# Projecting the keys of the first two tiles together, ahead of the halo and the values, in an eight-core streaming-encoder block

## The chip, the cores and the metric

The kernel runs on all eight NeuronCores of one Trainium2 chip, one launch. The metric is the device time of the slowest core in microseconds (us). Each core computes two 128-token tiles of the output (tile "core" and tile "15 - core" of the sequence), but needs the keys and values of all sixteen tiles, so each projects those for itself. No data passes between cores.

## The reference, cut to what matters

The input x has 2048 tokens of width 1024. One layer is computed:

```
h   = rms_norm(x, norm_mix_pre)
qa, ka, va, qd, kd, vd = split(h @ w_in)      # qa 512 wide, ka and va 128, qd, kd, vd 512 each
out_a = sliding-window attention with sinks(rope(qa), rope(ka), va)      # window 128 = 2 chunks of 64
out_b = differential attention(rope(qd), rope(kd), vd), chunk-causal, head-wise rms_norm
x   = x + rms_norm(concat(out_a, out_b) @ w_out, norm_mix_post)
h   = rms_norm(x, norm_ffn_pre)
x   = x + rms_norm((silu(h @ w_gate) * (h @ w_up)) @ w_down, norm_ffn_post)
```

Rope turns each head of 64 by half-rotation (x1 c - x2 s, x2 c + x1 s). The change concerns the projections of x by kd and vd, and of ka and va, and what follows on them up to the third tile.

## The kernel before, in words

**Products.** Each fp32 operand is split in two parts, hi (rounded by ScalarE or GpSimd) and lo (the rest, by VectorE), and a product is three matmuls: hi x hi, hi x lo, lo x hi (lines 1358 to 1360, `product`). The x tile, 128 x 128, is the loaded side, 512 columns of weights are the moving side. A projection of one tile runs over KC = 8 blocks of 128 rows.

**Tiles.** Tiles 0 and 1 are the core's own; HALO is a tile of the 64 tokens ahead of each own tile, needed for the sliding window. X_ORDER is 0, 1, HALO, 2, 3, ... 15 and X_TURN its inverse; xt_split counts split x tiles in that order. The x tiles have two buffers (xt_hi, xt_lo; tile t in buffer t % 2), so the load of tile t waits until the values of tile t - 2 are projected (line 456). The halo has buffers of its own.

**Own part.** With weight blocks streamed through a ring, TensorE projects the queries of tiles 0 and 1 (dq in banks 0 and 1, qa in banks 2 and 3), then their narrow keys and values (`own_kva(0)`, `own_kva(1)`, 256 columns), and turns the queries dq (`turn(0)`, `turn(1)`).

**Weights kept.** w_kd and w_vd (8 blocks of 128 x 512 each; KV_UNITS = 16) stay in SBUF. SyncE (SP) issues their loads; GpSimd makes wkv_hi (`hi_kvw`, line 585), VectorE wkv_lo (`lo_kvw`, line 981), counted by kvw_split. GpSimd makes all sixteen, then `lo_halo` (line 591), then the rstd of the halo, then the rope sums.

**Keys of a tile.** `project(i, 0)` puts keys in k_bank(i) and counts k_projected. `rope_parts(j)` on VectorE (lines 1009, 1011, 1013; counts rope_parted) reads the bank, multiplies by cos and sin; `rope_sum(j)` on GpSimd (line 597; rope_summed) adds the parts; `turn(j)` on TensorE (line 1403; rope_turned) transposes the sum into bank 6 or 7; `hi_k` on ScalarE (line 710) and `lo_k` on VectorE (line 1043) move it to `keys`. Job numbers j are 0, 1 for dq of slots 0 and 1, 2, 3 for qa, 4, 5, 6 for the narrow keys of tiles 0, 1 and HALO, and 7 + i (`job_of(i)`) for the keys of tile i. For jobs 2 to 6 `copy_turned` on VectorE takes the place of hi_k and lo_k. rope_parts(j) waits for rope_turned j - 1 and, from job 7 on, for rope_summed j (lines 999 to 1003). Values go from v_bank(i) to `values` by ScalarE's `copy_v` (line 724, v_copied).

**The order.** It is written out by hand for each engine. TensorE does, for tile 0: keys, values, then own_kva(2) (the halo). Tile 1: one key block, turns 2 and 3, four blocks, turns 4 and 5, three blocks, four value blocks, turns 6 and 7, four value blocks. Tile i from 2 on: four key blocks, turn of tile i - 1, four key blocks, a step of the sliding-window attention (`swa`), eight value blocks, another step. The first such step (the scores, line 1441) is behind tile 2's values. A tile's keys may only start when its bank has been read, by `rope_parted` of tile i - 2 (line 1411), and when x is split.

VectorE does: twelve lo_kvw, lo_q of both slots, four lo_kvw, rope_parts 2 to 5, the copies of turns 2 and 3, rope_parts(6), two copies, three small instructions for lambda, then tile by tile: lo_k(i - 1), rope_parts(7 + i), lo_x(i + 1). For i = 1 copy_turned(6) is ahead and lo_k(0) behind. ScalarE does, after the queries: copy_swa_v(2), then for each i: hi_k(i - 1), hi_x(i + 1), the squares for the norms, copy_v(i); at i = 1 hi_x(2), hi_k(0), squares, copy_v(1) and the exponential of lambda (line 865).

Of the functions below, the lines that matter most are the waits ahead of a projection:

```
elif v == 0:
    pe.wait_ge(rope_parted, (2, 3)[i] if i < 2 else job_of(i - 2) + 1)
    pe.wait_ge(xt_split, X_TURN[i] + 1)
```

Of the kernel before, what the change touches and what calls it, by code (L numbers as in the profile page):

```python
# [33 lines left out]
TILES = S // P  # L34
HALF = TILES // 2
KC = D // P
# [124 lines left out]
def build_program():  # L161
# [167 lines left out]
    TURN_BANK, O_BANK = 6, 7  # L329

    def k_bank(i):
        return 1 + i % 2

    def v_bank(i):
        return 3 * (i % 2) if i < TILES - 2 else (3, O_BANK)[i - (TILES - 2)]

    def turn_bank(j):
# [24 lines left out]
    def job_of(i):  # L362
        return JOBS_BEFORE + i
# [85 lines left out]
    with nc.Block() as block_:  # L449
# [115 lines left out]
        def _(pool):  # L565
# [12 lines left out]
            def x_rstd(n):  # L578
                t = X_ORDER[n]
                pool.wait_ge(squared, n + 1)  # L580
                rstd_of(rstd[:, t:t + 1], ss[:, t:t + 1], D).then_inc(rstd_ready, 1)
# [6 lines left out]
            def lo_halo():  # L588
                pool.wait_ge(xt_hi_done, X_TURN[HALO] + 1)
                pool.wait_ge(xt_split, X_TURN[HALO])  # L590
                pool.tensor_tensor(halo_lo[:, :, :], halo_raw[:, :, :], halo_hi[:, :, :].bitcast(F32), ALU.subtract)\
                    .then_inc(xt_split, 1)
# [40 lines left out]
            x_rstd(1)  # L633
            rope_sum(0)
            rope_sum(1)
            for n in range(KV_UNITS):
                hi_kvw(n)
            lo_halo()
            x_rstd(2)
            for j in range(2, JOBS_BEFORE):  # L640
                rope_sum(j)
# [21 lines left out]
        def _(act):  # L663
# [49 lines left out]
            def copy_swa_v(n):  # L713
                act.wait_ge(own_projected, 6 if n < 2 else 7)
                act.wait_ge(rstd_ready, n + 1)
                t = X_ORDER[n]
                bank, at_ = kva_place(n)
                act.activation(swa_v[:, n, :], ps[:, bank, at_ + KV:at_ + 2 * KV], ACT.Copy, scale=rstd[:, t:t + 1])\
                    .then_inc(swa_v_done, 1)
# [123 lines left out]
            q_lo_again(0)  # L843
            q_lo_again(1)
            copy_swa_v(2)
            for i in range(TILES):
                if i >= 2:
                    hi_k(i - 1)
                if 1 <= i < TILES - 1:
                    hi_x(i + 1)  # L850
                for what, s, g in swa_steps(i, 0):
                    if what == "scores":
                        swa_exp(s, g)
                    elif what == "turns":
                        swa_copy(s, g)
                if i == 1:
                    hi_k(0)
                for n in squares_beside(i):
                    square(n)
                if i < TILES - 2:  # L860
                    copy_v(i)
                if i == 1:

                    act.wait_ge(lam_step, 3)
                    act.activation(lam_dot[:, :], lam_dot[:, :], ACT.Exp).then_inc(lam_step, 1)
                for what, s, g in swa_steps(i, 1):
                    if what == "scores":
                        swa_exp(s, g)
                    elif what == "turns":
                        swa_copy(s, g)  # L870
# [85 lines left out]
        def _(dve):  # L956
# [21 lines left out]
            def lo_kvw(n):  # L978
                v, c = divmod(n, KC)
                dve.wait_ge(kvw_hi_done, n + 1)  # L980
                dve.scalar_tensor_tensor(wkv_lo[:, v, c, :], wkv_raw[:, v, c, :], g_mix_col[:, c:c + 1],  # L981
                                         wkv_hi[:, v, c, :].bitcast(F32), ALU.mult, ALU.subtract).then_inc(kvw_split, 1)
# [47 lines left out]
            def copy_turned(j):  # L1030
                dve.wait_ge(rope_turned, j + 1)
                if j < 4:
                    dve.tensor_copy(swa_qt[:, :, j - 2, :], ps[:, turn_bank(j), :].rearrange("p (a n) -> p a n", n=P))\
                        .then_inc(turned_read, 1)
                else:
                    dve.tensor_copy(swa_kt[:, j - 4, :], ps[:, turn_bank(j), 0:P]).then_inc(turned_read, 1)
# [172 lines left out]
            rope_parts(1)  # L1209
            for u in range(2 * KC, OWN_UNITS):  # L1210
                lo_own(u)
            for n in range(KC + 4):
                lo_kvw(n)
            lo_q(0)
            lo_q(1)
            for n in range(KC + 4, KV_UNITS):
                lo_kvw(n)
            for j in range(2, 4):
                rope_parts(j)
            rope_parts(4)  # L1220
            rope_parts(5)
            copy_turned(2)
            copy_turned(3)
            rope_parts(6)
            copy_turned(4)
            copy_turned(5)

            dve.wait_ge(consts_loaded, 16 * CONSTS)
            dve.tensor_tensor(lam_prod[:, 0, :], lam_in[:, 0, :], lam_in[:, 1, :], ALU.mult).then_inc(lam_step, 1)
# [4 lines left out]
            for i in range(TILES):  # L1234
                if i == 2:
                    dve.wait_ge(lam_step, 4)
                    dve.scalar_tensor_tensor(neg_lam[:, :], lam_dot[:, 1:2], LAMBDA_INIT, lam_dot[:, 0:1],
                                             ALU.subtract, ALU.subtract).then_inc(lam_step, 1)
                if i >= 2:
                    lo_k(i - 1)  # L1240
                if i == 1:
                    copy_turned(6)
                if i == TILES - 1:
                    top_of(0, *first[0])
                elif i == TILES - 2:
                    lo_x(i + 1)
                rope_parts(job_of(i))
                if 1 <= i < TILES - 2:
                    lo_x(i + 1)
                for what, s, g in swa_steps(i, 0):  # L1250
                    if what == "scores":
                        swa_top_of(s, g)
                    elif what == "out":
                        swa_out_of(s)
                if i == 1:
                    lo_k(0)
                for what, s, g in swa_steps(i, 1):
                    if what == "scores":
                        swa_top_of(s, g)
                    elif what == "out":  # L1260
                        swa_out_of(s)
# [93 lines left out]
        def _(pe):  # L1355
# [41 lines left out]
            def turn(j):  # L1397
                width = job_source(j)[1] * HD
                pe.wait_ge(rope_summed, j + 1)
                if j >= 2:  # L1400
                    pe.wait_ge(turned_read, j - 1)
                for a in range(width // P):
                    last = pe.transpose(ps[:, turn_bank(j), a * P:(a + 1) * P], rope_c[:, j % 2, a * P:(a + 1) * P], ident[:, :])  # L1403
                last.then_inc(rope_turned, 1)

            def project(i, v, first=0, end=KC):

                if first > 0:
                    pass
                elif v == 0:  # L1410
                    pe.wait_ge(rope_parted, (2, 3)[i] if i < 2 else job_of(i - 2) + 1)
                    pe.wait_ge(xt_split, X_TURN[i] + 1)
                elif i < 2:
                    pe.wait_ge(rope_parted, (1, 4)[i])
                elif i == TILES - 2:
                    pe.wait_ge(v_copied, i)
                elif i == TILES - 1:
                    pe.wait_ge(turned_read, job_of(i - 1) + 1)
                else:
                    pe.wait_ge(v_copied, i - 1)  # L1420
                hi, lo = split_of(i)
                bank = (k_bank, v_bank)[v](i)
                for c in range(first, end):
                    if i == 0:
                        pe.wait_ge(kvw_split, KC * v + c + 1)
                    last = product(ps[:, bank, :], hi[:, c, :], lo[:, c, :], wkv_hi[:, v, c, :], wkv_lo[:, v, c, :],
                                   c == 0, c == KC - 1)
                if end == KC:
                    last.then_inc((k_projected, v_projected)[v], 1)

            def swa_score(s, g):
                if s == 0 and g == 0:
# [186 lines left out]
            turn(0)  # L1619
            turn(1)  # L1620
            own_kva(1)
            for i in range(TILES - 2):
                if i == 1:
                    project(i, 0, 0, 1)
                    turn(2)
                    turn(3)
                    project(i, 0, 1, KC // 2 + 1)
                    turn(4)
                    turn(5)
                    project(i, 0, KC // 2 + 1, KC)  # L1630
                else:
                    project(i, 0, 0, KC // 2)
                    if i >= 2:
                        turn(job_of(i - 1))
                    project(i, 0, KC // 2, KC)
                swa(i, 0)
                project(i, 1, 0, KC // 2)
                if i == 1:
                    turn(6)
                    turn(job_of(0))  # L1640
                project(i, 1, KC // 2, KC)
                swa(i, 1)
                if i == 0:
                    own_kva(2)

            last, end, first, second = TILES - 2, TILES - 1, units_of(0), units_of(1)
            project(last, 0, 0, KC // 2)
# [175 lines left out]
```

## Time and profile before

| | |
|---|---|
| runs shown, us | 544.87, 545.58 (median), 565.8 |
| profiled execution: span of the slowest core (core 6) | 542.4 us; the cores have 540.3 to 542.4 |
| what lies around the span | the page gives no separate time of its own execution; the median is 3.2 us above its span |
| TensorE (PE) busy | 521.0 us, 96% |
| VectorE (DVE), ScalarE (ACT), GpSimd (POOL) busy | 57%, 48%, 17% |
| HBM read | 69.83 MB, 131 GB/s over the span |

Times in the profile count from the first instruction of the core. A timeline row gives the start, the duration, engine, line, instruction, result<-operands, shapes, and in brackets how long the engine had been idle before it and what released it. Ends of matmuls are modelled, and consecutive matmuls overlap, so starts are what to compare. Times run over the whole span; the change lies in its first sixth, 41 to 91 us.

### The profile page before, as it was taken

To read this page: it belongs to the slowest core of one execution; us is meant where nothing else is said; L and a number is where in the kernel's file an instruction comes from. 1 tells how busy PE (TensorE), PEld (TensorE's weight loads), DVE (VectorE), ACT (ScalarE), POOL (GpSimd) and SP (SyncE) were. 2 spreads that over 40 slices of the span, in tenths; PEclk is the share of its full clock that TensorE was granted. 3 is DMA by queue.
4 is the path that set the end of the run, shared out by engine and by line. 5 is a ranking of instruction groups with operands and counts; after the bars stand their busy time and mean duration, and the time that the engine had idled before them with its cause. 6 is when DMAs were issued, how large, how long until landed. Compare 5 with 4: busy or idle time off the path is not lost.

```text
span 542.4 us, 8526 instructions; the slowest of 8 cores (540.3 to 542.4 us)
## 1 busy us (share of the span) xinstructions
PE 521.0 (96%) x2572; PEld 428.1 (79%) x2579; DVE 311.2 (57%) x495; ACT 260.5 (48%) x477; POOL 94.2 (17%) x125
## 2 busy tenths in 40 slices
PE   7997899999999999999899999999999999999995
PEld 6784778888888888887587878878888888888884
DVE  3689665535624234436777885866555675458414
ACT  4673234562461232222677676756628265147421
POOL 1059442242131111210001332100000000000001
PEclk9999799999999999999999999999999999999998
DMA  7996234252330211110200059829787767667612
GB/s 182 316 303 206 77 129 133 86 146 69 122 112 5 76 55 45 44 44 1 77 1 2 2 138 298 215 78 265 245 195 181 191 177 189 187 182 182 193 39 77
DMA packets 36612, 71.42 MB, mean 132 GB/s; under 512 B 4181, under 2 KB 7765, under 8 KB 36570
## 3 DMA queue, kind: packets, MB, share of 16 engines
q1 hardware_dynamic: 36570, 70.89, 45.7%
q8 instruction: 22, 0.36, 0.3%
q14 instruction: 20, 0.16, 0.1%
HBM read 69.83 MB, written 1.05 MB: 131 GB/s over the span
## 4 chain that ended last, share of the span: by engine, by line
PE 83%; DVE 5%; DMA 5%; issue 3%; ACT 1%; SPq 1%; DVEq 0%; POOL 0%; POOLq 0%; ACTq 0%
PE ps L1358 23%; PE ps L1360 23%; PE ps L1359 23%; PE ps L1499 4%; PE ps L1526 3%; DMA own_raw<-w_dq 2%; DVE wkv_lo L981 2%; PE ps L1510 1%; PE ps L1403 1%; DMA wkv_raw<-w_kd 1%; DMA ring_raw<-w_gu 1%; PE ps L1464 1%; PE ps L1441 1%; PE ps L1595 1%; PE ps L1497 1%
## 5 line engine op out<-in xcount | busy, mean ns | idle before, releaser
L1358 PE MATMUL ps<-wkv_hi,xt_hi 128*128 128x512 f32 x256 | 104.2, 407 | 4.8 <-DVE wkv_lo L981 4.8
L1360 PE MATMUL ps<-wkv_hi,xt_lo 128*128 128x512 f32 x256 | 101.1, 395 | 0.0
L1359 PE MATMUL ps<-wkv_lo,xt_hi 128*128 128x512 f32 x256 | 100.7, 393 | 0.0
L1147 DVE SCALAR_TENSOR_TENSOR ring_lo<-ring_raw,columns,ring_hi 128x512 fp32r<-128x512 f32 x96 | 66.7, 749 | 14.2 <-ACT ring_hi L787 14.2
L1358 PE MATMUL ps<-ring_hi,h_hi 128*128 128x512 f32 x176 | 69.2, 393 | 1.2 <-DVE ring_lo L1147 1.2
L1043 DVE TENSOR_TENSOR keys<-ps,keys 64x512 fp32r<-64x512 f32 x32 | 22.1, 690 | 82.7 <-ACT keys L710 82.4
L1360 PE MATMUL ps<-ring_hi,h_lo 128*128 128x512 f32 x176 | 68.5, 389 | 0.0
L1359 PE MATMUL ps<-ring_lo,h_hi 128*128 128x512 f32 x176 | 68.5, 389 | 0.0
L787 ACT ACTIVATE ring_hi<-ring_raw,columns 128x512 fp32r<-128x512 f32 x96 | 62.7, 723 | 11.6 <-DMA ring_raw<-w_gu 11.0
L1358 PEld LDWEIGHTS ps<-wkv_hi,xt_hi 128*128 128x128 f32 x256 | 48.6, 190 | 17.3 <-issue 7.9
L1360 PEld LDWEIGHTS ps<-wkv_hi,xt_lo 128*128 128x128 f32 x256 | 48.6, 190 | 10.8
L1359 PEld LDWEIGHTS ps<-wkv_lo,xt_hi 128*128 128x128 f32 x256 | 48.8, 190 | 9.1
L597 POOL TENSOR_TENSOR rope_c<-rope_c,rope_s 128x512 f32<-128x512 f32 (+1 forms) x19 | 33.8, 1780 | 126.0 <-DVE rope_s L1013 119.7
L724 ACT ACTIVATE values<-ps,rstd 128x512 f32<-128x512 f32 x16 | 11.0, 686 | 61.4 <-PE ps L1360 61.4
L1358 PEld LDWEIGHTS ps<-ring_hi,h_hi 128*128 128x128 f32 x176 | 33.0, 188 | 8.7 <-issue 2.2
L1360 PEld LDWEIGHTS ps<-ring_hi,h_lo 128*128 128x128 f32 x176 | 33.0, 188 | 6.9
L1359 PEld LDWEIGHTS ps<-ring_lo,h_hi 128*128 128x128 f32 x176 | 33.1, 188 | 6.7
L1145 DVE TENSOR_TENSOR ring_lo<-ring_raw,ring_hi 128x512 fp32r<-128x512 f32 x48 | 30.7, 687 | 10.8 <-ACT ring_hi L785 10.6
L710 ACT ACTIVATE keys<-ps 64x512 fp32r<-64x512 f32 x32 | 19.0, 592 | 34.5 <-PE ps L1403 34.4
L1358 PE MATMUL ps<-ring_hi,gt_hi 128*128 128x512 f32 x88 | 34.4, 391 | 0.0
L1360 PE MATMUL ps<-ring_hi,gt_lo 128*128 128x512 f32 x88 | 34.3, 389 | 0.0
L1359 PE MATMUL ps<-ring_lo,gt_hi 128*128 128x512 f32 x88 | 34.2, 389 | 0.0
(166 smaller groups left out, 879.4 us busy)
## 6 DMA issues: line engine op xcount, KB each, us to landing
ring_raw<-w_gu SPq DMA_DIRECT2D x88, 256.0 KB, 4.2
ring_raw<-w_down SPq DMA_DIRECT2D x44, 256.0 KB, 3.8
xn_sb<-xn SPq DMA_DIRECT2D x17, 512.0 KB, 6.2
xt_raw<-xt SPq DMA_DIRECT2D x14, 512.0 KB, 3.6
ring_raw<-w_out SPq DMA_DIRECT2D x12, 256.0 KB, 7.9
own_raw<-w_dq SPq DMA_DIRECT2D x8, 256.0 KB, 9.6
own_raw<-w_qa SPq DMA_DIRECT2D x8, 256.0 KB, 10.4
wkv_raw<-w_kd SPq DMA_DIRECT2D x8, 256.0 KB, 8.2
```

The lines of the kernel that those rows point to most:

```text
L597: pool.tensor_tensor(rope_c[:, j % 2, 0:width], rope_c[:, j % 2, 0:width], swapped_of(j)[:, 0:width], ALU.add)\
L710: last = act.activation(keys[0:HD, POS[i], e::2, :], src[e * HD:(e + 1) * HD], ACT.Copy)
L724: act.activation(values[:, POS[i], :], ps[:, v_bank(i), :], ACT.Copy, scale=rstd[:, i:i + 1])\
L787: act.activation(hi, raw, ACT.Copy, scale=gain).then_inc(tail_hi_done, 1)
L1043: last = dve.tensor_tensor(keys[HD:P, POS[i], e::2, :], src[e * HD:(e + 1) * HD], keys[0:HD, POS[i], e::2, :].bitcast(F32), ALU.subtract)
L1145: dve.tensor_tensor(lo, raw, hi.bitcast(F32), ALU.subtract).then_inc(tail_split, 1)
L1147: dve.scalar_tensor_tensor(lo, raw, gain, hi.bitcast(F32), ALU.mult, ALU.subtract).then_inc(tail_split, 1)
L1358: pe.matmul(to, a_hi, b_hi, start=first, stop=False)
L1359: pe.matmul(to, a_hi, b_lo, start=False, stop=False)
L1360: return pe.matmul(to, a_lo, b_hi, start=False, stop=last)
L1499: last = pe.matmul(ps[:, b + n, :].rearrange("p (a n) -> p a n", n=P), qs[:, s, a, 2 * head + m, :], keys[:, pos:pos + 4, 2 * head + m, :] ...
L1526: last = pe.matmul(ps[:, O_BANK, 0:VD], at[:, group % 3, a, :], values[:, tile + a, head * VD:(head + 1) * VD], start=(tile + a == 0), sto ...
```

## The change

TensorE: after own_kva(1), a new loop `project_keys_together` takes each of the eight key blocks with tile 0 (bank 1) and with tile 1 (now bank 0), then own_kva(2), then the values of tile 0 (now bank 2), four value blocks of tile 1, turns 2 and 3, the other four, turns 4 and 5; tile 2 follows, with turn 6 in the middle of its keys, turn 7 (tile 0's keys) at their end, and turn 8 (tile 1's keys) in the middle of its values. The waits of the projections follow the new banks. GpSimd makes lo_halo after eight weight blocks instead of sixteen. VectorE makes eight lo_kvw, rope_parts(2) and (3), eight lo_kvw, lo_q; lo_x(2) is between the copies of turns 2, 3 and rope_parts(6), and rope_parts(7) comes before copy_turned(6) and the lambda instructions. ScalarE splits x tile 2 (hi_x(2)) before the loop over tiles.

```diff
     def k_bank(i):
-        return 1 + i % 2
+        return 1 + i % 2 if i != 1 else 0
     def v_bank(i):
+        if i == 0:
+            return 2
         return 3 * (i % 2) if i < TILES - 2 else (3, O_BANK)[i - (TILES - 2)]
...
-            for n in range(KV_UNITS):
+            for n in range(KC):
                 hi_kvw(n)
             lo_halo()
+            for n in range(KC, KV_UNITS):
+                hi_kvw(n)
             x_rstd(2)
...
             copy_swa_v(2)
+            hi_x(2)
             for i in range(TILES):
                 if i >= 2:
                     hi_k(i - 1)
-                if 1 <= i < TILES - 1:
+                if 2 <= i < TILES - 1:
                     hi_x(i + 1)
...
-            for n in range(KC + 4):
+            for n in range(KC):
+                lo_kvw(n)
+            rope_parts(2)
+            rope_parts(3)
+            for n in range(KC, KV_UNITS):
                 lo_kvw(n)
             lo_q(0)
             lo_q(1)
-            for n in range(KC + 4, KV_UNITS):
-                lo_kvw(n)
-            for j in range(2, 4):
-                rope_parts(j)
             rope_parts(4)
             rope_parts(5)
             copy_turned(2)
             copy_turned(3)
+            lo_x(2)
             rope_parts(6)
             copy_turned(4)
             copy_turned(5)
+            rope_parts(job_of(0))
+            copy_turned(6)
...
-                if i == 1:
-                    copy_turned(6)
...
-                rope_parts(job_of(i))
-                if 1 <= i < TILES - 2:
+                if i >= 1:
+                    rope_parts(job_of(i))
+                if 2 <= i < TILES - 2:
                     lo_x(i + 1)
...
                 elif v == 0:
-                    pe.wait_ge(rope_parted, (2, 3)[i] if i < 2 else job_of(i - 2) + 1)
+                    pe.wait_ge(rope_parted, job_of(i - 2) + 1)
                     pe.wait_ge(xt_split, X_TURN[i] + 1)
+                    if i == 3:
+                        pe.wait_ge(v_copied, 1)
                 elif i < 2:
-                    pe.wait_ge(rope_parted, (1, 4)[i])
+                    pe.wait_ge(rope_parted, (3, 4)[i])
+                elif i == 2:
+                    pe.wait_ge(rope_parted, job_of(1) + 1)
...
+            def project_keys_together():
+
+                pe.wait_ge(rope_parted, 2)
+                pe.wait_ge(xt_split, 2)
+                for c in range(KC):
+                    pe.wait_ge(kvw_split, c + 1)
+                    for i in range(2):
+                        last = product(ps[:, k_bank(i), :], xt_hi[:, i, c, :], xt_lo[:, i, c, :], wkv_hi[:, 0, c, :],
+                                       wkv_lo[:, 0, c, :], c == 0, c == KC - 1)
+                        if c == KC - 1:
+                            last.then_inc(k_projected, 1)
...
             own_kva(1)
-            for i in range(TILES - 2):
-                if i == 1:
-                    project(i, 0, 0, 1)
-                    turn(2)
-                    turn(3)
-                    project(i, 0, 1, KC // 2 + 1)
-                    turn(4)
-                    turn(5)
-                    project(i, 0, KC // 2 + 1, KC)
+            project_keys_together()
+            own_kva(2)
+            project(0, 1)
+            project(1, 1, 0, KC // 2)
+            turn(2)
+            turn(3)
+            project(1, 1, KC // 2, KC)
+            turn(4)
+            turn(5)
+            for i in range(2, TILES - 2):
+                project(i, 0, 0, KC // 2)
+                if i == 2:
+                    turn(6)
                 else:
-                    project(i, 0, 0, KC // 2)
-                    if i >= 2:
-                        turn(job_of(i - 1))
-                    project(i, 0, KC // 2, KC)
+                    turn(job_of(i - 1))
+                project(i, 0, KC // 2, KC)
+                if i == 2:
+                    turn(job_of(0))
                 swa(i, 0)
                 project(i, 1, 0, KC // 2)
-                if i == 1:
-                    turn(6)
-                    turn(job_of(0))
+                if i == 2:
+                    turn(job_of(1))
                 project(i, 1, KC // 2, KC)
                 swa(i, 1)
-                if i == 0:
-                    own_kva(2)
```

## Rows read from the trace of the kernel before

**Rows 1.** The page, part 1: busy time of each engine
```profile
PE 521.0 (96%) x2572; PEld 428.1 (79%) x2579; DVE 311.2 (57%) x495; ACT 260.5 (48%) x477; POOL 94.2 (17%) x125
```

**Rows 2.** Timeline of PE, core 6, 41 to 66 us
```profile
41.16 0.40 PE L1358 MATMUL ps<-wkv_hi,xt_hi 128*128 128x512 f32 x1
...
55.95 0.77 PE L1358 MATMUL ps<-wkv_hi,xt_hi 128*128 128x512 f32 x1 [3.83 <-DVE wkv_lo L981]
...
61.84 0.28 PE L1358 MATMUL ps<-own_hi,halo_hi 128*128 128x256 f32 x1
...
64.36 0.40 PE L1358 MATMUL ps<-wkv_hi,xt_hi 128*128 128x512 f32 x1
...
65.06 1.03 PE L1403 MATMUL ps<-ident,rope_c 128*128 128x128 f32 x8
```

**Rows 3.** Windows, core 6: stretch, length, PE busy (instructions), granted clock, DMA share, GB/s
```profile
56.00:57.00 1.00, 1.00 (x3) 0.50 0.07 16
```

**Rows 4.** Timeline of PE, core 0, the same two places
```profile
54.95 0.47 PE L1358 MATMUL ps<-wkv_hi,xt_hi 128*128 128x512 f32 x1 [3.82 <-DVE wkv_lo L981]
...
62.95 1.03 PE L1403 MATMUL ps<-ident,rope_c 128*128 128x128 f32 x8
```

**Rows 5.** Timeline of PE, core 6, 68 to 91 us
```profile
68.67 0.38 PE L1403 MATMUL ps<-ident,rope_c 128*128 128x128 f32 x2
...
74.38 0.63 PE L1403 MATMUL ps<-ident,rope_c 128*128 128x128 f32 x4 [0.41 <-DVE swa_kt L1036]
74.76 0.48 PE L1358 MATMUL ps<-wkv_hi,xt_hi 128*128 128x512 f32 x1
...
80.33 0.60 PE L1403 MATMUL ps<-ident,rope_c 128*128 128x128 f32 x4
...
89.07 1.71 PE L1441 MATMUL ps<-swa_kt,swa_qt 64*128 64x128 f32 x16
90.71 0.50 PE L1358 MATMUL ps<-wkv_hi,xt_hi 128*128 128x512 f32 x1
```

**Rows 6.** Timeline of DVE, core 6, 20 to 56 us
```profile
38.93 12.12 DVE L981 SCALAR_TENSOR_TENSOR wkv_lo<-wkv_raw,columns,wkv_hi 128x512 fp32r<-128x512 f32 x11 [0.67 <-POOL wkv_hi L585]
```

**Rows 7.** Timeline of POOL, core 6, 37 to 78 us
```profile
37.58 15.36 POOL L585 TENSOR_SCALAR wkv_hi<-wkv_raw,columns 128x512 fp32r<-128x512 f32 x15 [0.17 <-DMA wkv_raw<-w_kd]
52.91 2.35 POOL L591 TENSOR_TENSOR halo_lo<-halo_raw,halo_hi 128x1024 fp32r<-128x1024 f32 x1
...
59.50 1.29 POOL L597 TENSOR_TENSOR rope_c<-rope_c,rope_s 128x512 f32<-128x512 f32 x1 [2.63 <-DVE rope_s L1013]
...
70.00 0.46 POOL L597 TENSOR_TENSOR rope_c<-rope_c,rope_s 128x128 f32<-128x128 f32 x1 [2.19 <-DVE rope_s L1013]
...
76.13 2.14 POOL L597 TENSOR_TENSOR rope_c<-rope_c,rope_s 128x512 f32<-128x512 f32 x1 [1.02 <-DVE rope_s L1013]
```

**Rows 8.** Timeline of DVE, core 6, 65 to 83 us
```profile
65.83 0.35 DVE L1009 SCALAR_TENSOR_TENSOR rope_c<-ps,rstd,rope_sb 128x128 f32<-128x128 f32 x1 [5.03 <-PE ps L1403]
...
67.12 1.28 DVE L1033 COPY swa_qt<-ps 128x512 f32<-128x512 f32 x2
...
74.45 0.75 DVE L1009 SCALAR_TENSOR_TENSOR rope_c<-ps,rstd,rope_sb 128x512 f32<-128x512 f32 x1
...
75.90 1.22 DVE L963 TENSOR_TENSOR xt_lo<-xt_raw,xt_hi 128x1024 fp32r<-128x1024 f32 x1
...
82.32 1.39 DVE L1043 TENSOR_TENSOR keys<-ps,keys 64x512 fp32r<-64x512 f32 x2 [2.67 <-ACT keys L710]
```

**Rows 9.** Timeline of ACT, core 6, 75 to 80 us
```profile
75.11 1.20 ACT L710 ACTIVATE keys<-ps 64x512 fp32r<-64x512 f32 x2 [7.50 <-PE ps L1403]
...
79.20 0.19 ACT L865 ACTIVATE lam_dot<-lam_dot 128x2 f32<-128x2 f32 x1
```

**Rows 10.** The loads of x, whole span: what the tile view says of their time to landing
```profile
DMA to landing us min/median/max: 3.2/4.0/8.8
```

## The prediction

> **What bounds the kernel now.** I read the page's share of busy time first. TensorE is busy for 96% of the span [rows 1], so the time is TensorE's work, its few waits and the clock at which it runs; another engine counts only where TensorE waits for it. Next came TensorE's own timeline through the stage that the diff touches. A "product" below is the three 128x512 matmuls of one weight block and one x tile: eight take 80.33 - 74.76 = 5.57 us [rows 5], 0.69 us each where nothing waits. The key products of tile 0 begin at 41.16 us. Eight products later it should be 46.7; instead twelve products are spread up to about 52, then TensorE idles 3.83 us for wkv_lo, and starts again at 55.95 [rows 2]. The windows view shows what the idleness also did: the granted clock was 0.50 afterwards, the lower level of 1.2 GHz [rows 3]. From 55.95 to the turns at 65.06 five products and tile HALO's 24 matmuls ran: 9.11 us [rows 2]. At full clock these are 5 x 0.69 + 24 x 0.12 = 6.3 us (21 matmuls in 64.36 - 61.84 = 2.52 us [rows 2]); the low clock cost core 6 2.8 us. The same stretch took core 0 62.95 - 54.95 = 8.00 us [rows 4], a cost of 1.7 us. That pair bounds what a wait of nearly 4 us costs on top of itself.
>
> Why does TensorE wait there? VectorE makes wkv_lo at 12.12 / 11 = 1.10 us a block [rows 6], beside GpSimd's wkv_hi at 15.36 / 15 = 1.02 us [rows 7]. One tile's product eats a block in 0.69 us. Two tiles' products eat one in 1.38 us, which is slower than the supply.
>
> **The change, part by part.** All of it is counted on core 6, the slowest, against its 542.4 us span; the median of the runs shown, 545.58 us, is 3.2 us above that, and I keep the 3.2.
>
> 1. *Keys together.* Sixteen products from 41.16. Block n (n from 1) is ready at about 38.93 + 0.7 + 1.10(n - 1) and wanted at 41.16 + 1.38n: no stall. End 52.2.
>
> 2. *Halo keys and values.* They wait for halo_lo, which GpSimd now makes after eight blocks instead of sixteen: 37.58 + 7 x 1.02 = 44.7, plus 2.35 [rows 7] = 47.1, five before it is wanted. 24 x 0.12 = 2.9: end 55.1.
>
> 3. *Values.* VectorE finishes its eighth key block near 47.8 (halo_lo is beside it), then does the two moved rope_parts, 1.45 us each (75.90 - 74.45 [rows 8]), to 50.7, then eight blocks. At 1.10 each throughout, the last is ready at 59.5; TensorE wants it at 55.1 + 7 x 0.69 = 59.9. The price is 0 to 1.7 us (the upper end if each block takes as long as one of a pair 10% slower, or sits behind two rope sums of up to 2.14 us [rows 7]); I take 0, since GpSimd is free of its own blocks some 4 us before and VectorE then speeds up. lo_q now comes after these blocks and ends near 62.4, still before the turns.
>
> Which engine slows which can be read in GpSimd's rope sums: 1.29 us beside rope_parts (one input from PSUM), 2.14 us beside xt_lo (two from SBUF) [rows 7]. The Trainium skill, SBUF — State Buffer, section "Who interferes with whom", has that as a rule: a VectorE instruction with at most one SBUF input doesn't contend with GpSimd, one with two SBUF inputs does against a reading GpSimd operation. By that rule, the trace agrees, the two rope_parts put ahead of the value blocks let GpSimd run ahead and part 3 is 0; if they did contend it would be the upper 1.7.
>
> 4. *Turns 2 and 3* come after 16 + 12 products and the halo: T = 41.16 + 28 x 0.69 + 2.9 = 63.4, against 65.06 now. Turn 4 follows 3.61 us later as today (68.67 - 65.06 [rows 2, 5], four products between in both), turn 5 ends by T + 3.75 = 67.1.
>
> 5. *Project(2) is next at once.* Today eleven products (the rest of tile 1) stand between turn 5 and tile 2; now none. But k_bank(2) is bank 1, where tile 0's keys wait for rope_parts(7). So the wait for rope_parted 8, long satisfied today, becomes the path. VectorE's chain from T: first rope op of job 4 at T + 0.77, the two jobs and two copies end at T + 3.34 (67.12 + 1.28 - 65.06 [rows 2, 8]); lo_x(2) 1.22, to T + 4.55; rope_parts(6) 0.65 (two such in 67.12 - 65.83 = 1.29), to T + 5.2; GpSimd's sum of it, which rope_parts(7) waits for (rope_summed 7), 0.15 + 0.46 [rows 7], to T + 5.8; rope_parts(7) 0.1 + 1.45 and its tail, to T + 7.45; TensorE 0.13 later: R = T + 7.6 = 71.0. **TensorE idles 71.0 - 67.1 = 3.85 us**, as long as the wait removed. lo_x(2) itself isn't late: its load starts when tile 0's values end (60.7), lands about 4.0 later [rows 10], and ScalarE has its hi part before T + 3.3.
>
> 6. *The clock after it.* The removed wait cost 1.7 to 2.8 us by the low clock. This one is as long but comes after a dense stretch instead of one with gaps, so it could also cost 0. The slowest of eight cores sets the time, so I take 2.8.
>
> 7. *From R on.* Four products, turn 6, four products, turn 7 at R + 5.65 = 76.6 at full clock. rope_parts(8), after copy_turned(6) and three lambda instructions (1 us), ends about when project(2, 1) wants bank 0: 0 to 0.2 us, taken as 0.1 and lost in rounding. In SP's queue the load of x tile 3 stands behind that of rope table 3, which waits for rope_parts(7): it goes out at 71.0 and lands about 75, while lo_x(3) wants it after 82; cost 0. The new places of the banks (tile 0's values in bank 2, tile 1's keys in bank 0) ask for rope_parted 3, 4 and 9 and one copied value; the first two and the last are met microseconds ahead, 9 is the 0 to 0.2 above.
>
> 8. *A second wait, for lo_x(3).* Its rope_parts(9) is behind lo_k(1), that behind hi_k(1). ScalarE does hi_k(0) and two squares, copy_v and the lambda exp first: 79.20 + 0.19 - 74.38 = 5.0 us after turn 7 starts [rows 5, 9]. Then hi_k(1) 1.20 + 0.1, lo_k(1) 1.39, rope_parts(9) 1.45, lo_x(3) 1.22, 0.13 to TensorE [rows 8, 9]: 10.5. TensorE gets there after turn 7 (0.38), eight products (5.5), turn 8 (0.35) and the first scores (90.71 - 89.07 = 1.64, +0.1): 8.0. **Wait 2.5 us.** Today turn 8 stands before tile 2's last four key products and all its value products, so this chain is hidden; the move of turn 8 to the middle of the values takes the cover away. Project(3) starts at 76.6 + 10.5 = 87.1, against 90.71 now [rows 5]. From here the order is the same as before, and what VectorE has open (the first two tops) is what it has open today.
>
> **Sum.** Old stalls removed: 3.83, the six short gaps and low clock, 0.41 at turn 7 [rows 5]: with the two new waits set to nothing, project(3) would start at 87.1 - 3.85 - 2.5 = 80.8, a gain of 9.9. With the waits it is 90.71 - 87.1 = 3.6. Less 2.8 for the clock after the first wait: **0.8 us faster, 545.58 - 0.8 = 544.8 us**. I cost what comes after tile 3 at nothing: TensorE's order there is unchanged.
>
> **Rivals.**
> - *No new waits* (the change does all that it says): gain 9.9, 535.7 us. For it: parts 1 to 4 are all covered by rows. Against it: the wait for rope_parted 8 is in the code, and the chain behind turn 4 alone (rope_parts(6) 0.65, its sum 0.6, rope_parts(7) 1.55, to TensorE 0.13) is 2.9 us with no work of TensorE beside it.
> - *First wait, clock stays up*: gain 3.6, 542.0 us. For it: the engine was dense for 25 us before. Against it: the wait is as long as the one after which both cores shown lost 1.7 us or more.
> - *Slower: the clock falls a second time* after the wait of 2.5 us at project(3). The price is again 1.7 to 2.8, in tile 3; it decides the sign once it is above 0.8. Time 546.5 to 547.6, say 547.0. For it: eight cores each get a throw, and the slowest counts. Against it: 2.5 us is a third shorter than any wait for which the rows show a low clock.
> - *Value blocks late* (part 3 at 1.7, one place: VectorE's eighth value block): 544.8 + 1.7 = 546.5 us.
>
> **Chances.** Forecast 0.50; no new waits 0.06; clock stays up 0.14; clock falls twice 0.22; value blocks late 0.08. The range leaves out the first rival and holds the others, the time of the highest of them with 0.2 above it and of the lowest with 1.5 below (each wait of steps 5 and 8 could be some 0.7 shorter): 540.5 to 547.8 us. It spans both signs, and the forecast's own range is 543.7 to 545.9 (the clock's 1.7 in place of 2.8 below; 1.1 us above for pieces taken at their least). About 2%, 11 us, is what a measurement of this kernel can tell from no change. Only the no-wait case comes near the line at 534.7, so faster 0.03, within 2% 0.95, slower 0.02.
>
> **What would show it.** Right: no idle TensorE between 41 and 67; turns 2 and 3 near 63.4; an idle TensorE of 3.5 to 4.2 us before the first product of tile 2, with wkv blocks long ready and rope_s of line 1013 as its releaser; clock 0.50 in the windows after it; a second wait of 2 to 3 us before tile 3, released by xt_lo; tile 3 starting at 89 to 91. Wrong: tile 2 starting within a microsecond of turn 5 (step 5 falls), tile 3 starting before 86 (steps 5 or 8), gaps within the values of tile 0 (step 3), or any stage after tile 3 with a changed length.

## The result, and the profile after

The changed kernel took 1.0042 times the time of the kernel before (95% interval 1.0023 to 1.0061): 0.4% slower, some 2.3 us of 545. Its six runs have a median of 547.81 us (546.22 to 560.94) against 545.07; two of them, and one of before, are disturbed runs that the ratio leaves out. The profiled execution itself took 548.12 us, span 546.0.

The page's first part, of the slowest core (core 3), answers to [rows 1]:

```profile
PE 520.3 (95%) x2579; PEld 428.8 (79%) x2579; DVE 311.5 (57%) x495; ACT 259.7 (48%) x477; POOL 93.6 (17%) x125
```

TensorE's work is the same; its share of the span is a point less. So look at where it waits. Timeline of PE, core 6, the core of [rows 2, 5], 39 to 95 us:

```profile
39.80 0.40 PE L1365 MATMUL ps<-wkv_hi,xt_hi 128*128 128x512 f32 x1
...
50.71 0.28 PE L1365 MATMUL ps<-own_hi,halo_hi 128*128 128x256 f32 x1
...
53.58 0.40 PE L1365 MATMUL ps<-wkv_hi,xt_hi 128*128 128x512 f32 x1
...
61.99 1.03 PE L1410 MATMUL ps<-ident,rope_c 128*128 128x128 f32 x8
...
65.61 0.38 PE L1410 MATMUL ps<-ident,rope_c 128*128 128x128 f32 x2
69.60 0.77 PE L1365 MATMUL ps<-wkv_hi,xt_hi 128*128 128x512 f32 x1 [3.61 <-DVE rope_s L1018]
...
78.15 0.60 PE L1410 MATMUL ps<-ident,rope_c 128*128 128x128 f32 x4
...
84.64 1.71 PE L1464 MATMUL ps<-swa_kt,swa_qt 64*128 64x128 f32 x16
88.69 0.47 PE L1365 MATMUL ps<-wkv_hi,xt_hi 128*128 128x512 f32 x1 [2.34 <-DVE xt_lo L968]
...
93.11 0.60 PE L1410 MATMUL ps<-ident,rope_c 128*128 128x128 f32 x4
```

The first part of the timeline is what the change promises: the sixteen key products take 50.71 - 39.80 = 10.9 us without a gap, the halo and the values follow, and turn 2 comes 22.2 us after the first key product, against 65.06 - 41.16 = 23.9 [rows 2]. Then TensorE idles 3.61 us for rope_parts of tile 0's keys, and 2.34 us for xt_lo of tile 3. The waits are there on all eight cores: 3.58 to 4.18 us and 2.29 to 2.34 us. After both the clock is down, on all eight. Windows of core 6 (stretch, length, busy time of PE, its weight loads, DVE, ACT and POOL, granted clock, DMA share, GB/s), which answer to [rows 3]:

```profile
72.00:73.00 1.00, 1.00 (x4) 0.81 (x3) 0.00 (x0) 0.00 (x0) 0.00 (x0) 0.50 0.52 188
...
80.00:81.00 1.00, 1.00 (x6) 0.82 (x5) 0.84 (x2) 1.00 (x3) 0.00 (x0) 1.00 0.00 0
...
91.00:92.00 1.00, 1.00 (x4) 0.81 (x3) 0.79 (x3) 0.54 (x3) 0.49 (x1) 0.50 0.96 385
94.00:95.00 1.00, 1.00 (x6) 0.82 (x5) 0.00 (x0) 0.99 (x3) 0.00 (x0) 1.00 0.00 0
```

The second 0.50 is what the forecast left out. From tile 3's start to its turn are 93.11 - 88.69 = 4.42 us here. Before, the same turn came 93.58 - 90.71 = 2.87 us after tile 3's start [rows 5]; PE's timeline of the kernel before, core 6:

```profile
93.58 0.60 PE L1403 MATMUL ps<-ident,rope_c 128*128 128x128 f32 x4
```

One measure serves for all kernels below: the **opening stretch**, from a core's first key product to the first product after the second pair of scores (the start of tile 3's values), where all orders have done the same work. On core 6 that is 57.3 us before and 58.2 after; the median of the eight cores goes from 56.8 to 58.0. What comes behind the stretch takes what it took: 444.3 us in the median against 444.0. Core 3, the slowest of the profiled execution, has a stretch of 60.1 us after. TensorE's timeline of core 3 shows that it has two more gaps:

```profile
59.31 0.47 PE L1365 MATMUL ps<-wkv_hi,xt_hi 128*128 128x512 f32 x1 [0.72 <-DVE wkv_lo L986]
...
61.00 0.47 PE L1365 MATMUL ps<-wkv_hi,xt_hi 128*128 128x512 f32 x1 [0.76 <-DVE wkv_lo L986]
```

### The profile page after: what moved, and what is told of

It is laid out like the page before. It is cut to its first block, busy times and chain, and to the rows that moved or that the text cites. A ratio compares the mean times of both kernels' runs of the same rounds, so it can differ in the third digit from the quotient of the medians.

```text
span 546.0 us, 8532 instructions; the slowest of 8 cores (540.8 to 546.0 us)
## 1 busy us (share of the span) xinstructions
PE 520.3 (95%) x2579; PEld 428.8 (79%) x2579; DVE 311.5 (57%) x495; ACT 259.7 (48%) x477; POOL 93.6 (17%) x125
## 4 chain that ended last, share of the span: by engine, by line
PE 80%; DMA 6%; DVE 5%; issue 4%; ACT 3%; SPq 1%; DVEq 0%; POOL 0%; POOLq 0%; ACTq 0%
PE ps L1365 22%; PE ps L1367 22%; PE ps L1366 22%; PE ps L1522 3%; PE ps L1549 3%; DVE wkv_lo L986 2%; DMA own_raw<-w_qa 2%; DMA ring_raw<-w_out 2%; DMA wkv_raw<-w_kd 2%; PE ps L1533 1%; PE ps L1410 1%; PE ps L1487 1%; PE ps L1464 1%; PE ps L1520 1%; DMA xt_raw<-xt 1%
## 5 line engine op out<-in xcount | busy, mean ns | idle before, releaser
L1367 PEld LDWEIGHTS ps<-wkv_hi,xt_lo 128*128 128x128 f32 x256 | 49.1, 192 | 10.9
L789 ACT ACTIVATE ring_hi<-ring_raw 128x512 fp32r<-128x512 f32 x48 | 27.7, 633 | 14.2 <-DMA ring_raw<-w_down 12.5
## 6 DMA issues: line engine op xcount, KB each, us to landing
own_raw<-w_qa SPq DMA_DIRECT2D x8, 256.0 KB, 10.5
```

The source lines that it names most:

```text
L789: act.activation(hi, raw, ACT.Copy).then_inc(tail_hi_done, 1)
L1367: return pe.matmul(to, a_lo, b_hi, start=False, stop=last)
```

## The experiments

Ten kernels, and the changed kernel once more, each timed against the kernel before on the same chip. All start from the changed kernel. They ran in three groups on three chips (the first: both waits filled, the bank, x tile 3 early, e5; the second: the first wait filled, e6, e7, e8; the third: e9, e10, e11), so kernels of different groups are compared through their ratios. Numbers e1 to e11 name the runs; the diffs are excerpts.

**Filled waits (e2).** Theory A: the loss is two waits, each with a low clock behind it. The filler, 34 transposes of the identity into bank 4 ahead of tile 2 and 20 into bank 2 ahead of tile 3, keeps TensorE busy without shortening a wait.

```diff
+            pe.wait_ge(rope_parted, 6)
+            fill(4, 34)
             for i in range(2, TILES - 2):
+                if i == 3:
+                    pe.wait_ge(v_copied, 1)
+                    fill(2, 20)
                 project(i, 0, 0, KC // 2)
```

> TensorE's two new waits are filled with transposes of a constant (34 ahead of tile 2's keys, 20 ahead of tile 3's) into a bank that nobody reads; nothing else differs from the changed kernel. Theory A (the cost is two waits, each followed by a stretch at the lower clock, as on all eight cores of the changed kernel): the waits stay, the granted clock stays 1.00 at both places, and the time falls by the 1.7 to 2.8 us after the first wait and by 1.5 to 1.7 us after the second: 3.5 to 4.5 us below the changed kernel, 2 us below the kernel before (ratio 0.996). Rival B (the slowest core is set by late value blocks, and the waits and the clock are the same on all cores and cancel against before): less than 1 us is gained, ratio 1.002 to 1.004. Rival C (the clock falls by itself after the denser start, whatever TensorE does in the wait): no gain, ratio 1.004.

Measured: 0.993 (0.990 to 0.996). Median opening stretch 54.3 us, 3.8 below the changed kernel's. PE's timeline of core 6 and two of its windows:

```profile
65.20 3.88 PE L1444 MATMUL ps<-ident 128*128 128x128 f32 x34
...
82.82 2.40 PE L1444 MATMUL ps<-ident 128*128 128x128 f32 x20
```

```profile
72.00:73.00 1.00, 1.00 (x6) 0.83 (x6) 0.68 (x4) 0.00 (x0) 0.00 (x0) 1.00 0.08 29
...
86.00:87.00 1.00, 1.00 (x6) 0.82 (x5) 0.79 (x5) 0.00 (x0) 0.77 (x3) 1.00 0.91 254
```

The waits are as long as they were, only full; the clock is 1.00 behind both, on all eight cores. With useless work added, the kernel is faster than before. Rivals B and C fall. The median stretch gained what theory A expected (3.5 to 4.5 us); the ratio fell by more, 1.1% or some 6 us against the changed kernel's, with an interval 3 us wide. Where the rest comes from isn't shown.

**The first filled alone (e1)** (the filler ahead of tile 3 left out).

> Only the first wait (ahead of tile 2's keys) is filled with 34 transposes of a constant; tile 3's wait stays empty. If the low clock after each wait is a cost of its own and they add up (filling both gained 1.1% over the changed kernel), this keeps the clock at 1.00 after the first wait and at 0.50 for 3.4 us after the second, and lands 1.5 to 2 us above the kernel with both filled: ratio to before 0.996 to 0.998. Rival (filling the first alone decides, the second drop comes only because of the first): no low clock at tile 3 either, ratio 0.993.

Measured: 0.998 (0.997 to 0.999), median stretch 55.2 us. Windows of core 6:

```profile
72.00:73.00 1.00, 1.00 (x7) 0.80 (x6) 0.00 (x0) 0.00 (x0) 0.76 (x3) 1.00 0.74 124
...
90.00:91.00 1.00, 1.00 (x4) 0.81 (x3) 0.59 (x4) 0.11 (x1) 0.00 (x0) 0.50 0.87 340
```

The second fall doesn't need the first. It is there on six of eight cores; cores 0 and 2 keep 1.00 after the same wait, and that gives the price of this fall within one kernel. PE's timeline of core 6, where the clock fell, from tile 3's start to its turn, then of core 0, where it didn't:

```profile
87.02 0.47 PE L1365 MATMUL ps<-wkv_hi,xt_hi 128*128 128x512 f32 x1 [2.30 <-DVE xt_lo L968]
...
91.44 0.60 PE L1410 MATMUL ps<-ident,rope_c 128*128 128x128 f32 x4
```

```profile
86.25 0.47 PE L1365 MATMUL ps<-wkv_hi,xt_hi 128*128 128x512 f32 x1 [2.30 <-ACT values L728]
...
89.07 0.60 PE L1410 MATMUL ps<-ident,rope_c 128*128 128x128 f32 x4
```

These are 4.42 and 2.82 us: the fall cost 1.6 us here, and filling it as well took the ratio from 0.998 to 0.993. The two costs add up.

**Tile 2's keys in another bank (e3).** They go to bank 2, which is free once tile 0's values are copied, and that copy is made earlier.

```diff
-        return 1 + i % 2 if i != 1 else 0
+        return (1, 0, 2)[i] if i < 3 else 1 + i % 2
...
-                    pe.wait_ge(rope_parted, job_of(i - 2) + 1)
+                    if i == 2:
+                        pe.wait_ge(v_copied, 1)
+                    else:
+                        pe.wait_ge(rope_parted, job_of(2 if i == 3 else i - 2) + 1)
...
             copy_swa_v(2)
+            copy_v(0)
             hi_x(2)
```

> The changed kernel with tile 2's keys in bank 2 (free once tile 0's values are copied) instead of bank 1, so that they no longer wait for rope_parts of tile 0's keys; tile 3's keys stay in bank 2. Theory A: the first wait shrinks from 3.6 to about 1 us (lo_x(2) is next), the clock stays up there, tile 3's wait stays 2.3 us with its low clock. Gain over the changed kernel 2.6 + 1.7 to 2.8 = 4.3 to 5.4 us: ratio to before 0.994 to 0.996. Rival B (late value blocks): under 1 us, 1.003.

Measured: 0.991 (0.988 to 0.994), median stretch 52.0 us. PE's timeline of core 0:

```profile
68.60 0.47 PE L1366 MATMUL ps<-wkv_hi,xt_hi 128*128 128x512 f32 x1 [1.28 <-DVE xt_lo L969]
75.17 0.47 PE L1366 MATMUL ps<-wkv_hi,xt_hi 128*128 128x512 f32 x1 [0.28 <-DVE rope_s L1019]
84.69 0.74 PE L1366 MATMUL ps<-wkv_hi,xt_hi 128*128 128x512 f32 x1 [1.66 <-DVE xt_lo L969]
```

What held tile 2 was the bank, and next late is lo_x(2), 0.6 to 1.3 us. At tile 3 the wait shrank as well, to 1.7 us, where 2.3 was expected: a short wait of TensorE for rope_s, hidden until now, delays turn 8 by half a microsecond (3.7 us after turn 7 on core 0, 3.2 on core 6 of the changed kernel), and the chain behind turn 7 has that time more. Still the clock fell there on six cores of eight. The ratio came out below the 0.994 to 0.996 expected.

**x tile 3 split early (e4).**

```diff
                 if i == 1:
                     hi_k(0)
-                for n in squares_beside(i):
+                    hi_x(3)
+                for n in (squares_beside(1) + squares_beside(2) if i == 2 else () if i == 1 else squares_beside(i)):
                     square(n)
...
                 if i == 1:
                     lo_k(0)
+                    lo_x(3)
```

> The changed kernel with the split of x tile 3 (hi on ScalarE, lo on VectorE) done right after tile 0's keys are stored, in time in which both engines idle, and two squares moved behind hi_k(1). Theory A: the second wait (2.3 us) goes and its low clock (1.5 us) too; the first wait and its low clock stay. Gain over the changed kernel about 3.5 to 4 us, ratio to before 0.996 to 0.998. Rival B: under 1 us. A rival on the second wait (it is not lo_x but the bank or the scores that end last): the wait stays over 1.5 us.

Measured: 1.002 (1.000 to 1.004) where 0.996 to 0.998 was expected, not told from the changed kernel's by its interval; median stretch 54.6 us, but up to 57.6. The wait at tile 3 is gone on every core, so the rival on it falls; what was gained was in part lost again at the next, second pair of scores, where TensorE waited 0.4 to 2.3 us on all eight cores. PE's timeline of core 4, and below it ACT's:

```profile
70.40 0.77 PE L1367 MATMUL ps<-wkv_hi,xt_hi 128*128 128x512 f32 x1 [3.95 <-DVE rope_s L1019]
94.99 2.76 PE L1466 MATMUL ps<-swa_kt,swa_qt 64*128 64x128 f32 x16 [2.10 <-ACT swa_probs L739]
```

```profile
88.74 1.06 ACT L694 ACTIVATE junk<-xn_sb 128x1024 bf16<-128x1024 f32 x1 [2.83 <-DMA xn_sb<-xn]
92.07 1.06 ACT L694 ACTIVATE junk<-xn_sb 128x1024 bf16<-128x1024 f32 x1 [2.18 <-DMA xn_sb<-xn]
```

My edit had put two squares behind hi_k(1); the loads of the next xn wait for squares, ScalarE then stood 2.8 and 2.2 us in front of data not landed, and the exponentials of the scores stood behind it. The next kernel (e6, its diff against e4) tests that by moving the two squares to where ScalarE idles:

```diff
                 if i == 1:
+                    square(4)
+                    square(5)
                     hi_k(0)
                     hi_x(3)
-                for n in (squares_beside(1) + squares_beside(2) if i == 2 else () if i == 1 else squares_beside(i)):
+                for n in () if i == 1 else squares_beside(i):
                     square(n)
```

> The changed kernel with x tile 3 split early as in e4_split_early, but squares 4 and 5 taken ahead of hi_k(0), in ScalarE's idle time, instead of behind hi_k(1). e4's trace showed that its gain at tile 3 (2.3 us of wait and the low clock gone) was given back at the third pair of scores, which waited up to 2.3 us for swa_probs behind squares whose xn had not landed. If that is the cause: no wait there, ratio to before 0.994 to 0.997 (first wait and its low clock stay). Rival (the scores are late because the tops are late on VectorE): the wait for swa_probs stays, ratio 1.002.

Measured: 0.994 (0.992 to 0.996), as expected, median stretch 52.8 us. No core waits at the scores in question (the second pair of the whole run). Between 60 and 99 us core 4 has one wait left:

```profile
70.77 0.77 PE L1369 MATMUL ps<-wkv_hi,xt_hi 128*128 128x512 f32 x1 [3.61 <-DVE rope_s L1021]
```

**Both edits together** (the other bank and the early split), first with the squares behind hi_k(1) (e5), then with them ahead of hi_k(0) (e7).

> The two edits together (tile 2's keys in bank 2, x tile 3 split early). Theory A: both waits go but for 1 us, no low clock between 60 and 95 us: gain over the changed kernel 8 to 9.5 us, over the kernel before 6 to 7 us, ratio 0.987 to 0.989. If the gains were limited by something later (the stage after tile 3 or the tail), less than the sum of the two edits alone would show, and the stretch from tile 3 to the end would be longer than before.

> Tile 2's keys in bank 2, x tile 3 split early, squares 4 and 5 ahead of hi_k(0). All cores then should look like the fastest core of e5_both (532.4 us span) in the stretch to tile 3: no low clock after 12 us, waits of 0.6 us before tile 2 and under 0.6 us behind. Ratio to before 0.983 to 0.987, 8 us below before. Rival (late value blocks set the slowest core): 0.988 to 0.990.

Measured: 0.994 (0.991 to 0.997) and 0.991 (0.989 to 0.994); median stretches 50.5 and 49.2 us. Both missed the expected ratio, though the median core did what was expected. Theory A explains the median core, not the slowest: in e5 the scores' wait was 2 us on two cores; in e7 three cores had stretches of 51.3 to 52.1 us. Two cores of each also took 1.4 to 3.5 us more than the median behind the stretch; in e5 the low clock after the scores' wait runs on there, in e7 TensorE waits 1.8 and 1.5 us near 316 us.

**Late value blocks.** rope_parts(3) moved behind the value blocks, on top of e7 (e8) and, alone, in the changed kernel (e10); the changed kernel ran again beside the latter (e11).

```diff
             rope_parts(2)
-            rope_parts(3)
             for n in range(KC, KV_UNITS):
                 lo_kvw(n)
+            rope_parts(3)
```

> e7_both_squares with rope_parts of job 3 behind the eight value blocks instead of ahead of them, so that each value block's lo part is ready 1.45 us sooner. If late value blocks cost the slowest core its 1.5 us (two gaps of 0.7 on core 3 of the changed kernel), those gaps go, and the time falls by 0 to 1 us against e7. Rival (they are late because of GpSimd's hi parts or the loads): the gaps stay and nothing is gained.

> The changed kernel with one line moved: rope_parts of job 3 behind the value blocks. The two waits and their low clock stay. If late value blocks are part of what the change costs on the slowest core, the time falls by 0.5 to 1.5 us against the changed kernel (ratio to before 1.001 to 1.003, against the changed kernel's on the same chip). Rival (they only cost cores that are not the slowest): no difference.

> The changed kernel once more, beside the two others on the same chip. All theories: ratio to before 1.002 to 1.006, both waits on every core (3.6 and 2.3 us), a low clock after each on most cores.

Measured: e8 0.991 (0.989 to 0.993), the same as e7; e10 1.0023 (1.0007 to 1.0039) beside e11 1.0034 (1.0016 to 1.0051). The gaps for wkv_lo among the values are on two cores of the changed kernel, three of e11 and one of e7. Over the nine kernels and reruns with rope_parts(3) ahead of the value blocks they are on 22 of 72 cores; over e8, e9 and e10, which have it behind, on none of 24. So VectorE's order decides whether they come. What they cost in time isn't settled: the intervals of e10 and e11 overlap. The second run of the changed kernel confirms its ratio.

**What still held single cores.** In e8, core 0 (stretch 51.9 us): PE's timeline, then ACT's.

```profile
83.34 0.77 PE L1370 MATMUL ps<-wkv_hi,xt_hi 128*128 128x512 f32 x1 [1.81 <-DVE rope_s L1022]
```

```profile
77.03 1.06 ACT L674 ACTIVATE xt_hi<-xt_raw 128x1024 fp32r<-128x1024 f32 x1 [2.36 <-DMA xt_raw<-xt]
```

x tile 3 had landed late there. On every core its load is queued behind the rope table's; on core 0 it went out at 70.34 us and took 6.6 us to land, on core 1, which had no such wait, 69.97 and 3.9. Tile 3's keys in bank 2 wait for all that follows its split on VectorE. Both were removed at once, so the next run doesn't tell them apart (e9, its diff against e8):

```diff
-        return (1, 0, 2)[i] if i < 3 else 1 + i % 2
+        return (1, 0, 2, 1)[i] if i < 4 else 1 + i % 2
...
-                        pe.wait_ge(rope_parted, job_of(2 if i == 3 else i - 2) + 1)
+                        pe.wait_ge(rope_parted, job_of({3: 1, 4: 3}.get(i, i - 2)) + 1)
...
-                if i + 2 < TILES:
+                if i + 2 < TILES and i != 1:
                     load_xt(i + 2)
...
+                if i == 0:
+                    load_xt(3)
                 if i + 2 < TILES:
                     load_rope(X_TURN[i + 2])
```

> e8_rope3_later with tile 3's keys in bank 1 (read long ago) instead of bank 2, tile 4's in bank 1, and with the load of x tile 3 issued ahead of the load of the rope table, which waits for rope_parts of tile 0's keys. In e7 and e8 three cores in eight still waited 1.4 to 1.8 us at tile 3, for rope_parts of tile 2, because x tile 3 had landed late and with it came lo_x(3) and lo_k(1). If that is what sets the slowest core: no wait over 0.8 us and no low clock between 12 us and the end on any core, spans 531 to 535 us, ratio to before 0.982 to 0.986. Rival (the slowest core is set by what differs between cores ahead of 41 us, the loads of the weights): as e8, 0.990.

Measured: **0.9867 (0.984 to 0.990), 7.3 us faster than before and 9.5 faster than the changed kernel**; spans 530.9 to 535.3 us, median stretch 48.8 us, at most 49.4. The slowest core, 7, has two waits left between 39 and 95 us:

```profile
68.38 0.47 PE L1372 MATMUL ps<-wkv_hi,xt_hi 128*128 128x512 f32 x1 [1.00 <-DVE xt_lo L974]
74.95 0.47 PE L1372 MATMUL ps<-wkv_hi,xt_hi 128*128 128x512 f32 x1 [0.29 <-DVE rope_s L1024]
```

The ratio is a hair above the 0.982 to 0.986 expected, which its interval holds. The waits ahead of tile 2 are 0.6 to 1.3 us, over 0.8 on four cores where none was expected to be. The clock stays at 1.00 on all eight cores from 17 us to the last 4 us of the span.

The opening stretch of all kernels, the median of the eight cores and the longest:

| kernel | ratio to before | median stretch, us | longest, us |
|---|---|---|---|
| before | 1 | 56.8 | 57.5 |
| changed (and again, e11) | 1.0042 (1.0034) | 58.0 (58.2) | 60.1 (60.3) |
| changed, late value blocks mended (e10) | 1.0023 | 57.2 | 58.4 |
| first wait filled (e1) | 0.998 | 55.2 | 56.6 |
| both filled (e2) | 0.993 | 54.3 | 55.4 |
| other bank for tile 2 (e3) | 0.991 | 52.0 | 53.6 |
| x tile 3 early (e4) | 1.002 | 54.6 | 57.6 |
| x tile 3 early, squares mended (e6) | 0.994 | 52.8 | 53.8 |
| both (e5) | 0.994 | 50.5 | 52.9 |
| both, squares mended (e7) | 0.991 | 49.2 | 52.1 |
| the same, late value blocks mended (e8) | 0.991 | 49.0 | 51.9 |
| all, no waits (e9) | 0.987 | 48.8 | 49.4 |

## Why the prediction was wrong

The forecast was 544.8 us, a gain of 0.8; the kernel lost 2.3. Its sign was wrong. The mechanism was the third rival's ("the clock falls a second time"), given 0.22, with 547.0 us. The forecast had both waits right; what it missed stands in part 8 and, on some cores, in part 3.

- *Parts 1 and 2* (keys together, halo) held: no gap, 10.9 us for sixteen products (11.0 expected), 2.87 for the halo (2.9).
- *Part 3* (values) missed in its price on the core that counts. The prediction let VectorE speed up once GpSimd had finished its own blocks. On core 6 it did so for two blocks only: four blocks took 4.19 us (49.34 to 53.53), the next two 1.33, and the last two, beside GpSimd's rope sums, 3.48. The eight took 9.00 us, 1.13 each, no less than the 1.10 worked out. The sums took 1.44 and 1.74 us, against 1.29 beside rope_parts. Timeline of DVE, core 6; what the view of line 986 says of the same blocks (shortest, median and longest in ns); timeline of POOL:

```profile
49.34 9.00 DVE L986 SCALAR_TENSOR_TENSOR wkv_lo<-wkv_raw,columns,wkv_hi 128x512 fp32r<-128x512 f32 x8
```

```profile
L986 DVE SCALAR_TENSOR_TENSOR wkv_lo<-wkv_raw,columns,wkv_hi x8: 740/1176/1779, 49.3 to 56.6; 128x512 fp32r<-128x512 f32 x8
```

```profile
54.65 1.44 POOL L599 TENSOR_TENSOR rope_c<-rope_c,rope_s 128x512 f32<-128x512 f32 x1
56.05 1.74 POOL L599 TENSOR_TENSOR rope_c<-rope_c,rope_s_own 128x512 f32<-128x512 f32 x1
```

  On core 6 that still sufficed; on core 3, whose value blocks began 2.5 us later, it gave the two gaps, 1.5 us, within the 0 to 1.7 stated. The prediction was worked out on one core, and the slowest of eight sets the time (though core 3 isn't the slowest in every run). The rule cited there, from the Trainium skill, SBUF — State Buffer, "Who interferes with whom", holds in this trace: the moved rope_parts took 1.45 us each beside GpSimd, as alone. The inference from it to a price of 0 was what failed, since the rope sums, too, read SBUF against blocks with two SBUF inputs.
- *Parts 4 and 5* held nearly to the hundredth: turn 2 at 22.2 us after the start (22.2 worked out); from turn 5's end, counted as in the prediction (turn 2 plus 3.75, 65.75), to tile 2 are 69.60 - 65.75 = 3.85 us of idleness (3.85 worked out), released by rope_s.
- *Part 6*, 1.7 to 2.8 for the clock after the first wait: core 6 needed 78.15 - 69.60 = 8.55 us to turn 7 where 5.65 were worked out, 2.9 us more. Over the eight cores it was 1.5 to 1.6 us on three and 2.5 to 2.9 on five, and it was lost on all of them. The rival "clock stays up" is out: behind this wait it was at 0.50 on all eight.
- *Part 8*: turn 7 to tile 3, 10.54 us (10.5 worked out), with a wait of 2.34 us (2.5 worked out). Up to there core 6 stood 0.66 us better than before: 88.69 - 39.80 = 48.89 against 90.71 - 41.16 = 49.55, nearly the 0.8 forecast. (The median core stood 0.4 better: core 6 had one of the dearer falls before, so the removed cost was taken high.) **The step that failed is what stands behind it.** The prediction priced the second wait at its length and the clock at nothing, for "2.5 us is a third shorter than any wait for which the rows show a low clock". That no row showed it was no evidence; the trace of before has no wait of that length in this part. The clock fell on all eight cores; that cost 1.5 us on seven of them and 2.7 us on core 7, and on core 6 it turns a gain of 0.66 us into a loss of 0.9. The two fillers show it by experiment: filling the second wait as well took the ratio from 0.998 to 0.993, and within e1 the two cores without this fall were 1.4 to 1.6 us quicker there than the six others.
- *The no-wait rival* said 9.9 us of gain, 535.7 us. It was wrong of this change, but its size was nearly right of the idea: with the waits removed 7.3 us came, with waits of 0.6 to 1.3 us left.

The range, 540.5 to 547.8, ended just short of the median of 547.81 us; the ratio on 545.07 us gives 547.4.

## What to carry to other kernels

When work is moved forward in front of a dependent tile, list for the first product behind it every wait it has (bank, operand, queue), and write down what had hidden each; here a bank reused two tiles later cost 3.6 us, and giving it another bank was the larger part of a 9.5 us repair (7.1 us alone, e3). Price a wait of TensorE like these (2.3 to 4.2 us) at its length plus the 1.5 to 3 us that the clock cost behind them on most cores; that no row shows a fall after a shorter wait is no reason for a price of 0. When an edit moves work on a second engine, look at what its completion lets the queues load: two squares moved behind another instruction undid some 4.5 us (e4 at 1.002, e6 at 0.994).

## What the runs showed of the hardware that was not expected

The granted clock fell to 0.50 (1.2 GHz) after a wait of 2.3 us behind the score matmuls on all eight cores of the changed kernel, on six of eight with the first wait filled, and on six of eight after 1.7 us (e3). The shortest waits with a fall behind them were 1.4 us at tile 3 (e8, core 7) and 1.0 us at the second pair of scores (e4, core 3). Waits of 0.6 to 1.3 us ahead of tile 2, behind dense products, left it at 1.00 on every core. The reverse is there too: it stayed at 1.00 after a wait of 3.6 us on core 1 of e6 and core 6 of e4. Transposes of a constant in the gap, 0.11 us each, kept it at 1.00, and the kernel with 54 of them was 1.1% faster than the same without, by the two ratios (0.993 and 1.0042). The Trainium skill, TensorE: Matmul & The Clock Gate, "What's actually happening", says that the lower clock is the default and that activity releases it. These runs agree as far as they show it: the clock fell behind idleness, came back while TensorE worked, and work of no use kept it up. Why some cores kept the full clock after the same wait as others isn't settled here.
